# A decoder layer on one core: the first norm's root moved from the evictions into x

### What does this kernel compute?

```python
xn = rmsnorm(x, p['g_mix_norm'])            # x * rsqrt(mean(x*x) + eps) * g
z = xn @ p['w_in']                          # 2048 -> 5120
q, k, v, u, h, gb, gc = jnp.split(z, SPLITS, axis=-1)
o_att = attend(q, k, v)                     # dilated sliding windows, prompt and samples
y_ssm, h_re, h_im = ssm_mixer(u, p, ssm_h0) # diagonal state space, associative scan, GLU
y_conv, conv_state = conv_mixer(h, gb, gc, p['conv_w'], conv_buf)
mixed = concat([rmsnorm(o_att, g1), rmsnorm(y_ssm, g2), rmsnorm(y_conv, g3)])
x = x + mixed @ p['w_out']
xn = rmsnorm(x, p['g_ffn_norm'])
x = x + (silu(xn @ p['w_gate']) * (xn @ p['w_up'])) @ p['w_down']
y = rmsnorm(x, g_final)
```

### Which lines change?

From the third block on, x is used with the root already in it. In slots 12 to 19 VectorE multiplies two tiles of `x1` a slot by `rstd` in place (`normed_x`), ScalarE writes their new high parts into `xh` once TensorE has used the old ones in the second block (`normed_high`), and a slot later VectorE writes the low parts into `xl` (`normed_low`). TensorE waits for these in the third block. The first two blocks are evicted as before. The other eight blocks are evicted by plain copies on ScalarE (`plain_evict`), three ahead of the slot's weight split and one behind it. GpSimd waits for the new low parts before it writes over `x1`.

```diff
+NORM_SLOT, PLAIN = 12, 2
...
+            def normed_high(j):
+                for k in range(2 * j, 2 * j + 2):
+                    act.wait_ge(S["x_norm"], k + 1)
+                    act.wait_ge(S["unit_done"], SPL + U_IN + j + 1)
+                    act.activation(xh[:, k, :], x1[:, k, :], ACT.Copy, scale=vec[:, V_MIX + k:V_MIX + k + 1]).then_inc(S["r_hi"], 1)
+            def plain_evict(u, n):
+                group, _, _ = group_of(u)
+                if n < 3:
+                    act.wait_ge(S["bank_done"], 3 * group + n + 1)
+                else:
+                    act.wait_ge(S["unit_done"], SPL + u + 1)
...
+                act.activation(z[:, 4 * BLOCKS[group] + n, :], ps[:, n, 0:NT], ACT.Copy).then_inc(S["z_done"], 1)
...
+                if is_last(s) and 2 * U_IN <= s < N_IN:
+                    for n in range(3):
+                        plain_evict(s, n)
                 if s + 3 >= U_IN:
                     high(s + 2)
+                if is_last(s) and 2 * U_IN <= s < N_IN:
+                    plain_evict(s, 3)
+                if NORM_SLOT <= s < NORM_SLOT + U_IN:
+                    normed_high(s - NORM_SLOT)
...
+            def normed_x(j):
+                for k in range(2 * j, 2 * j + 2):
+                    v.tensor_tensor(x1[:, k, :], x1[:, k, :], rstd[:], ALU.mult).then_inc(S["x_norm"], 1)
+            def normed_low(j):
+                for k in range(2 * j, 2 * j + 2):
+                    dve.wait_ge(S["r_hi"], k + 1)
+                    v.scalar_tensor_tensor(out=xl[:, k, :], in0=x1[:, k, :], scalar=vec[:, V_MIX + k:V_MIX + k + 1],
+                                           in1=xh[:, k, :].bitcast(F32), op0=ALU.mult, op1=ALU.subtract).then_inc(S["r_lo"], 1)
...
-                if is_last(s) and s >= 2 * U_IN - 1:
+                if is_last(s) and (s == 2 * U_IN - 1 or s >= N_IN):
                     evict(s, 0)
                     evict(s, 1)
...
                 if s + 3 >= U_IN:
                     low(s + 2)
+                if NORM_SLOT <= s < NORM_SLOT + U_IN:
+                    normed_x(s - NORM_SLOT)
+                if NORM_SLOT < s <= NORM_SLOT + U_IN:
+                    normed_low(s - NORM_SLOT - 1)
...
-            pool.wait_ge(S["m_lo"], KT)
+            pool.wait_ge(S["r_lo"], KT)
...
+                            if n == 0 and 2 * U_IN <= u < 3 * U_IN:
+                                pe.wait_ge(S["r_lo"], k + 1)
```

More of the change, by code:

```diff
@@ L319, in build @@
         ones_set sq_ready sq_added sq_used pool_sq var_ready root_ready rstd_step rstd_ready m_hi m_lo
-        x_tile half_in half_next warmed hi_first lo_first cf_ready sq_joined sq_paired roots_ready rstd_spread rstd_copied
+        x_norm r_hi r_lo x_tile half_in half_next warmed hi_first lo_first cf_ready sq_joined sq_paired roots_ready rstd_spread rstd_copied
         w_hi w_lo unit_done bank_done z_done x_done free0 free1 x_att
@@ L632, in x_high @@
                 gained_high(V_MIX, j, 2)
+            def normed_high(j):
[9 more added lines that the diff above has]
+                    act.wait_ge(S["unit_done"], SPL + u + 1)
+                if group == PLAIN:
+                    act.wait_ge(S["z_done"], 4 * PLAIN)
+                if BLOCKS[group] == 2:
+                    act.wait_ge(S["x_proj"], ST)
+                if BLOCKS[group] == 0:
+                    act.wait_ge(S["c_done"], ST)
+                act.activation(z[:, 4 * BLOCKS[group] + n, :], ps[:, n, 0:NT], ACT.Copy).then_inc(S["z_done"], 1)
             def high(u):
@@ L997, in evict @@
                 if u < N_IN:
[L998 to L1001, removed]
                     v.tensor_tensor(z[:, 4 * BLOCKS[group] + n, :], ps[:, bank, 0:NT], rstd[:], ALU.mult).then_inc(S["z_done"], 1)
@@ L1171, in _ @@
                     prompt_masks(r)
-                if is_last(s) and s >= 2 * U_IN - 1 and s != N_IN - 1:
+                if is_last(s) and (s == 2 * U_IN - 1 or s >= N_IN):
                     evict(s, 2)
@@ L1177, in _ @@
                         mask_scores(b, step_)
-                if s == N_IN - 1:
-                    evict(s, 2)
-                    evict(s, 3)
                 if s + 3 >= U_IN:
                     low(s + 2)
+                if NORM_SLOT <= s < NORM_SLOT + U_IN:
+                    normed_x(s - NORM_SLOT)
+                if NORM_SLOT < s <= NORM_SLOT + U_IN:
+                    normed_low(s - NORM_SLOT - 1)
                 if 3 <= s < 7:
@@ L1880, in unit @@
                             pe.wait_ge(S["m_lo"], ready)
+                        if n == 0 and 2 * U_IN <= u < 3 * U_IN:
+                            pe.wait_ge(S["r_lo"], ready)
                         first = j == 0 and kk == 0
```

### Where does the old version spend its time?

How to read it: one execution, slowest core, us unless ns; L and a number is a source line. 1 busy time by engine, 2 the same in 40 slices (tenths; PEclk the granted TensorE clock), 3 DMA queues, 4 the chain that set the end, 5 groups by cost and what they waited for, 6 DMA issues and landing times.

```text
span 1507.3 us, 27167 instructions
## 1 busy us (share of the span) xinstructions
PE 1494.9 (99%) x11095; PEld 1414.1 (94%) x11095; DVE 824.6 (55%) x1075; ACT 584.6 (39%) x792; POOL 221.7 (15%) x316
## 2 busy tenths in 40 slices
PE   9999999999999999999999999999999999999997
PEld 9999777777778999999999999999999999999997
DVE  7669899964566677444444444444444433333434
ACT  6333434446545354333333333333333323333332
POOL 7874344500630000000000000000000000000100
PEclk9999999999999999999999999999999999999999
DMA  7557899999987444444444444444444444444442
GB/s 270 187 160 246 293 370 371 335 367 356 345 316 263 155 149 145 154 153 144 150 153 147 146 153 150 144 151 153 145 148 153 147 147 153 152 143 153 150 151 105
DMA packets 83282, 296.59 MB, mean 197 GB/s; under 512 B 9984, under 2 KB 11136, under 8 KB 82816
## 3 DMA queue, kind: packets, MB, share of 16 engines
q1 hardware_dynamic: 82624, 294.34, 57.6%
q10 hardware_dynamic: 576, 1.08, 0.2%
HBM read 289.31 MB, written 5.43 MB: 196 GB/s over the span
## 4 chain that ended last, share of the span: by engine, by line
PE 90%; DVE 5%; POOL 2%; issue 1%; ACT 1%; DMA 0%; DVEq 0%; ACTq 0%
PE ps L2001 20%; PE ps L2002 20%; PE ps L2000 20%; PE ps L1846 6%; PE ps L1884 3%; PE ps L1848 3%; PE ps L1890 2%; PE ps L1885 2%; PE ps L1658 2%; PE ps L1687 2%; DVE wlo L986 1%; PE ps L1952 1%; PE ps L1953 1%; PE ps L1951 1%; POOL par L1425 1%
## 5 line engine op out<-in xcount | busy, mean ns | idle before, releaser
L1300 DVE TENSOR_TENSOR wlo<-raw,whi 128x1024 fp32r<-128x1024 f32 x264 | 325.2, 1232 | 519.9 <-ACT whi L863 519.8
L863 ACT ACTIVATE whi<-raw 128x1024 fp32r<-128x1024 f32 x264 | 279.9, 1060 | 606.2 <-PE ps L2002 601.7
L2002 PE MATMUL ps<-xh,wlo 128*128 128x320 f32 x1400 | 432.6, 309 | 0.0
L2000 PE MATMUL ps<-xh,whi 128*128 128x320 f32 x1400 | 432.6, 309 | 0.0
L2001 PE MATMUL ps<-xl,whi 128*128 128x320 f32 x1400 | 432.6, 309 | 0.0
L2000 PEld LDWEIGHTS ps<-xh,whi 128*128 128x128 f32 x1400 | 262.8, 188 | 0.0
L2002 PEld LDWEIGHTS ps<-xh,wlo 128*128 128x128 f32 x1400 | 262.8, 188 | 0.0
L2001 PEld LDWEIGHTS ps<-xl,whi 128*128 128x128 f32 x1400 | 262.8, 188 | 0.0
L2000 PE MATMUL ps<-hh,whi 128*128 128x320 f32 x696 | 215.1, 309 | 0.0
L2001 PE MATMUL ps<-hl,whi 128*128 128x320 f32 x696 | 215.1, 309 | 0.0
L2002 PE MATMUL ps<-hh,wlo 128*128 128x320 f32 x696 | 215.1, 309 | 0.0
(11 more groups left out here) (335 smaller groups left out, 1804.1 us busy)
## 6 DMA issues: line engine op xcount, KB each, us to landing
raw<-in_w_gu SPq DMA_DIRECT2D x176, 512.0 KB, 3.5
raw<-in_w_dn SPq DMA_DIRECT2D x88, 512.0 KB, 3.5
raw<-in_w_in SPq DMA_DIRECT2D x78, 512.0 KB, 5.9
kv<-in_ck SPq DMA_DIRECT2D x76, 512.0 KB, 6.7
kv<-in_cv SPq DMA_DIRECT2D x64, 512.0 KB, 7.7
raw<-in_w_out SPq DMA_DIRECT2D x32, 512.0 KB, 3.7
raw<-in_cv SPq DMA_DIRECT2D x16, 512.0 KB, 7.7
out_kv<-z SPq DMA_DIRECT2D x2, 1280.0 KB, 12.4
```

Source lines behind the costliest of these rows:

```text
L863: act.activation(whi[:, j % SPL, :], raw[:, j % RAW, :], ACT.Copy).then_inc(S["w_hi"], 1)
L1300: v.tensor_tensor(wlo[:, j % SPL, :], raw[:, j % RAW, :], whi[:, j % SPL, :].bitcast(F32), ALU.subtract) \
L2000: t_.matmul(out, whi[:, slot, w], ah[:, k, :], start=(k == 0), stop=False)
L2002: last = t_.matmul(out, wlo[:, slot, w], ah[:, k, :], start=False, stop=(k == 2 * units - 1))
```

### What were the times without the change?

| what | value |
|---|---|
| time, median of 3 runs | 1509.57 us (1508.52 to 1509.91) |
| profiled execution: its own time, span | 1509.26 us, 1507.3 us |
| TensorE matmuls busy | 1494.9 us, 99% |
| VectorE / ScalarE / GpSimd busy | 824.6 (55%) / 584.6 (39%) / 221.7 us (15%) |
| chain that ended last, by engine | PE 90%, DVE 5%, POOL 2%, issue 1%, ACT 1% |
| ScalarE's split of one unit, mean (line 638) | 1058 ns |
| VectorE busy, 50 to 75 us / 75 to 100 us | 19.30 / 12.05 of 25 us |
| VectorE busy, 100 to 300 us by pieces of 50 us or less | 24.08, 24.37 of 25; 44.56, 46.84, 45.15 of 50 |
| granted TensorE clock | 0.998 |

### What happened to the run time?

The edit hardly moved the run time (+0.46%).

The change makes the kernel slower: 1516.47 us median (1514.80 to 1517.07, 6 runs) against 1509.55 us (1508.52 to 1509.91, 6 runs), ratio 1.0046, 95% interval 1.0033 to 1.0058. The profiled execution took 1516.05 us.

A forecast was written before the change was run, and what follows sets the result against it. TensorE, 99% busy, was taken as the bound where the change acts. A wait of 4 us less 1 at slot 24 less 0.5 for evictions gave some 2.5 to 3 us: 1512.4 us, range 1508.0 to 1516.0.

The forecast's parts named there:

- the direction: Whole kernel: slower given 0.47, within 0.2% 0.38, faster 0.15; some 2.5 to 3 us lost.
- the evictions on ScalarE: After 98 us: 28 block evictions taken off VectorE, in slots where it waits anyway, gain 0.5 us.
- the case for a faster kernel: From 100 to 300 us: 18 us freed on VectorE shorten the chain, early slots hide the additions: 1506 us; faster 0.15.
- the wait for the matrices: Behind TensorE's unit 18: matrices ready at about 78.4 to 79.6 us, so TensorE waits 3.5 to 4.7 us.
- the size of the new operations: Slots 12 to 20: 32 new VectorE operations on 128x320 tiles take 13 to 17 us in about 28 us.
- that one wait takes the whole loss: Early slots: the only loss counted is TensorE's 3.5 to 4.7 us of waiting for the state space's matrices.
- A smaller term that did not come: Slot 24: perhaps 1 us of the wait is absorbed, where parameter work on GpSimd holds things up.

### Why the direction was right and the size was not

**The main cause.** The change puts 32 operations on VectorE into nine slots in which it has too little idle time, while GpSimd works, and there they take 20.0 us (641 and 690 ns each). With GpSimd's tables of powers left out the same operations took 15.1 us (482 and 543 ns), and the kernel 1511.02 us instead of 1516.47, against 1508.86 us for the kernel before beside it. So of the loss of 6.9 us some 4.8 us go when GpSimd is idle (4.4 us by the two traces, counted from slot 12), and some 2.2 us stay. Of the time that VectorE saves there, 4.9 us are the new operations; its splits and matrices give some 0.6 us more, an estimate from their mean durations in the two traces. The kernel before without these tables was not run; in its trace TensorE waits for only 1.1 us from 50 to 480 us, so it had little to gain.

**Right: the evictions on ScalarE are worth nothing.** It was said that the 28 evictions taken off VectorE stand in slots in which it waits anyway, worth 0.5 us. The kernel before with only this half of the change took 1509.02 us against 1509.04; VectorE's idle time ahead of its weight splits grew from 12.1 to 19.7 us. In the changed kernel the lag of 7.1 us at slot 24 was still there at the end. That VectorE is over 90% busy from 100 to 300 us, the case for a faster kernel, did not count: TensorE was not waiting for these operations.

**Half right, and in part by luck: the wait for the matrices.** They were forecast for 78.4 to 79.6 us and ended at 79.58 us. But the twelve new operations ahead of that end took 6.6 us from start to start, more than the 5.0 to 6.3 us of the forecast, and VectorE began the stretch 0.4 us later; what made up for it is that the four products of the matrices happened to take 1.0 us less than before (the first 0.73 us instead of 1.22). The wait itself was 2.0 us and not 3.5 to 4.7, because TensorE came late too: at unit 16 it had waited 1.4 us for the first block's evictions, which now stand behind new operations, a wait that the forecast did not have. All in all it began its transposes 5.0 us late.

**Wrong: the size of the new operations.** This is the step that failed. They were priced from evictions, 0.42 us each back to back, and from one other low part, 0.52 us: 13 to 17 us. They took 20.0. The evictions have one input in the accumulators. The other low part has two inputs in SBUF and ran beside GpSimd as well (busy for 1.64 of 1.90 us, with other operations), so why it took only 0.52 us is not shown; it was no price for these slots. With GpSimd idle the 15.1 us lie within the forecast price, the kernel lost 2.2 us where 2.5 to 3 were forecast, and the chain ran as forecast, over VectorE to the matrices and then over TensorE. The trace of before had the warning: two products of 128x512 took 1.22 and 1.24 us, and the next of the same size 0.72.

```profile
67.15 1.22 DVE L1067 TENSOR_TENSOR btmp<-bmat,par 128x512 f32<-128x512 f32 x1
68.30 1.24 DVE L1068 TENSOR_TENSOR btmp<-bmat,par 128x512 f32<-128x512 f32 x1
69.45 0.72 DVE L1069 TENSOR_TENSOR btmp<-bmat,par 128x512 f32<-128x512 f32 x1
```

Beside the two long ones GpSimd did two products of 128x256, from 66.14 to 68.98 us; beside the short one a copy and two memsets.

The Trainium skill says this in SBUF — State Buffer, Who interferes with whom: outside VectorE's two-port modes, a VectorE instruction with two inputs in SBUF contends with a GpSimd instruction that reads SBUF, and one with at most one such input does not. The trace agrees: multiplications of x by the root (two inputs in SBUF) took 479 to 979 ns with GpSimd at work and 478 to 487 ns without, and evictions (one input in the accumulators) 476 ns with it.

**Wrong: that one wait takes the whole loss.** The forecast followed VectorE to the end of the matrices and stopped. Fourteen of the 32 operations came behind, and VectorE did not catch up: the chain that ended last stays on VectorE and ScalarE's splits until TensorE starts again at 93.07 us, 13.5 us after the matrices. Moving work shows it: with the matrices four slots later the kernel took 1517.46 us, and with the first block's evictions put ahead as well 1517.29 us. The wait for the matrices had shrunk from 2.0 to 0.8 us and in the second of these runs that for the evictions was gone, but waits for weight splits of 1.0 and 1.2 us came in their place. In such a stretch the named wait is only where the lag becomes visible.

**Not seen: the way over ScalarE.** ScalarE writes x's new high parts ahead of its next weight split, and these wait for VectorE's multiplication. So VectorE's split, the multiplication, the high part and ScalarE's split form a ring, 3.85, 4.09 and 4.6 us a round in the kernel without the 16 low parts; TensorE needs 3.52 us for a unit. That kernel still took 1511.95 us against 1508.86, although the 9.6 us that the multiplications take in the changed kernel and the 9.4 us that VectorE had idle from 56 to 84 us before seemed to match. The ring is a part of the reason: TensorE's lag grew there from 1.9 to 3.1 us behind these rounds. The first 1.9 us had arisen at the evictions and at the matrices.

**A smaller term that did not come:** 1 us was to be absorbed at slot 24. The lag was 7.1 us two slots earlier, at slot 24 and, within 0.15 us, at the end.

**The clock.** Behind the 2.0 us wait the granted clock was 0.50 (1.2 GHz) for 3.3 us, and TensorE's lag grew from 5.1 to 6.6 us over that unit; the forecast had no such term. It is not the cause: the chain of the changed kernel lies on VectorE in this stretch, and with the clock at 1.00 throughout 54 to 106 us (matrices and evictions moved) the kernel was as slow. The Trainium skill has two clock levels, set by how busy the engine has been, in TensorE: Matmul & The Clock Gate, What's actually happening. The trace agrees, with 1.2 GHz right behind an idle stretch.

What stays open: the 2.2 us that are left with GpSimd idle arise before the transposes, where the chain lies on VectorE with two crossings to ScalarE's splits. How they divide between the amount of work and these crossings was not tried.

### What carries over to other kernels?

Price a new VectorE operation from one with its inputs in the same memories and with the same work going on beside it, not from one of its size: two inputs in SBUF beside a busy GpSimd cost some 30% more here than alone (641 against 482 ns, 690 against 543 ns). Where an engine is overloaded for several units, add up its work against its idle time over the whole stretch; moving single waits changed nothing here. Time freed on an engine counts only where the engine after it waits for that very operation.

### What did the runs show of the hardware?

GpSimd and VectorE slowed each other. The new operations took 641 and 690 ns on average with GpSimd at work, and 482 and 543 ns with it idle; VectorE's weight split differed little (1283 ns on average from 55 to 96 us in the change, 1262 ns with GpSimd idle). GpSimd's own work suffered too: the 41 calls of the six lines that make its powers took 20.4 us from 55 to 90 us in the kernel before, and 25.6 us from 55 to 95 us in the changed one.

A TensorE wait of 2.0 us was followed by the lower clock in three kernels: the changed one, the one with the matrices four slots later, and the one with TensorE kept busy at the matrices. Behind the wait of 1.6 us with GpSimd's tables left out, and the waits of up to 1.2 us with matrices and evictions moved, the granted clock stayed at 1.00.
